# Two transformer blocks on one core: unread products of constants taken out of the second block and its router

**Profiler page.** One profiled execution on the slowest core, in us unless ns is written; L12 is line 12 of the kernel. 1 busy time (PEld: TensorE's weight loads), 2 busy tenths in 40 slices (PEclk: granted clock), 3 DMA queues, 4 the chain that ended last, 5 costly groups with the idle time before them and its releaser, 6 DMA issues.

```text
span 2287.5 us, 23801 instructions
## 1 busy us (share of the span) xinstructions
PE 1786.9 (78%) x10294; PEld 1012.6 (44%) x10294; DVE 506.2 (22%) x1137; ACT 312.8 (14%) x740; POOL 53.8 (2%) x93
## 2 busy tenths in 40 slices
PE   7999999999999999998656666566665656666666
PEld 4877785877785677553212222121222212222212
DVE  3254322154322354642000000000100000000001
ACT  1123401123411022320000000000000000000001
POOL 1000000000003000100000000000000000000000
PEclk9999999999999999999778778777877878887777
DMA  9674453454463424389999999999999999999996
GB/s 330 200 237 174 163 169 105 169 191 173 170 214 128 149 93 148 124 330 399 427 429 426 427 428 428 427 427 430 426 428 428 427 428 425 429 428 428 427 428 275
DMA packets 126367, 714.31 MB, mean 312 GB/s; under 512 B 11561, under 2 KB 16233, under 8 KB 96447
## 3 DMA queue, kind: packets, MB, share of 16 engines
q1 hardware_dynamic: 117840, 698.12, 75.2%
q10 hardware_dynamic: 6151, 8.77, 1.2%
q0 software_dynamic: 2272, 5.90, 1.1%
HBM read 708.95 MB, written 3.80 MB: 312 GB/s over the span
## 4 chain that ended last, share of the span: by engine, by line
PE 50%; DMA 45%; DVE 2%; SPq 1%; ACT 1%; issue 1%; POOL 0%; DVEq 0%; ACTq 0%; POOLq 0%
DMA arena<-in_w_up_dram 22%; DMA arena<-in_w_down_dram 21%; PE banks L871 14%; PE banks L2707 5%; PE banks L1857 4%; PE banks L937 4%; PE banks L1862 3%; PE banks L945 2%; PE banks L2739 2%; PE banks L2747 2%; DMA arena<-in_w_mods_dram 2%; PE banks L1001 1%; PE banks L1029 1%; PE banks L1011 1%; PE banks L957 1%
## 5 line engine op out<-in xcount | busy, mean ns | idle before, releaser
L2707 PE MATMUL banks<-arena 128*32 128x512 f32 (+2 forms) x3072 | 421.6, 687 | 327.0 <-DMA arena<-in_w_up_dram 327.0
L2707 PEld LDWEIGHTS banks<-arena 128*32 128x32 f32 x3072 | 132.2, 132 | 585.7 <-issue 582.5
L871 PE MATMUL banks<-arena 128*128 128x256 f32 x1536 | 343.0, 380 | 0.0
L871 PEld LDWEIGHTS banks<-arena 128*128 128x128 f32 x1536 | 288.1, 190 | 40.5 <-issue 3.7
L2739 PE MATMUL banks<-arena 128*32 128x512 f32 x1280 | 206.0, 795 | 91.8 <-DMA arena<-in_w_down_dram 91.8
L2739 PEld LDWEIGHTS banks<-arena 128*32 128x32 f32 x1280 | 44.5, 133 | 227.6 <-DMA arena<-in_w_down_dram 127.4
L2835 DVE SCALAR_TENSOR_TENSOR arena<-arena,banks 64x512 f32<-64x512 f32 (+1 forms) x48 | 30.5, 634 | 516.4 <-ACT arena L2758 515.4
L2758 ACT ACTIVATE arena<-banks 64x512 f32<-64x512 f32 (+1 forms) x48 | 26.6, 554 | 819.9 <-PE banks L2707 818.5
L1857 PE MATMUL banks<-arena 128*128 128x256 f32 x512 | 113.6, 380 | 1.4 <-DVE arena L2271 0.7
L1857 PEld LDWEIGHTS banks<-arena 128*128 128x128 f32 x512 | 96.1, 190 | 16.1 <-issue 3.8
L2842 DVE COPY arena<-banks 128x512 f32<-128x512 f32 x16 | 11.1, 691 | 347.5 <-PE banks L2748 347.5
(11 more groups left out here) (346 smaller groups left out, 1655.2 us busy)
## 6 DMA issues: line engine op xcount, KB each, us to landing
arena<-in_w_gate_dram SPq DMA_DIRECT2D x60, 2752.0 KB, 35.9
arena<-in_w_up_dram SPq DMA_DIRECT2D x60, 2752.0 KB, 32.7
arena<-in_w_down_dram SPq DMA_DIRECT2D x64, 2048.0 KB, 31.3
arena<-in_w_in_dram SPq DMA_DIRECT2D x68, 1024.0 KB, 8.3
arena<-in_w_mods_dram SPq DMA_DIRECT2D x48, 1024.0 KB, 7.4
arena<-in_w_down_dram SPq DMA_DIRECT2D x32, 1024.0 KB, 27.1
arena<-in_w_out_dram SPq DMA_DIRECT2D x12, 1024.0 KB, 5.1
arena<-in_w_gate_dram SPq DMA_DIRECT2D x8, 1376.0 KB, 11.4
```

The lines of the kernel that those rows point to most:

```text
L871: mm = pe.matmul(b[:, i * S:i * S + S], w, rhs[:, kt, :], start=kt == 0, stop=kt == 7)
L2707: mm = pe.matmul(bank[pc][32 * g:32 * g + 32, 0:w_], xsT[:, kt, CAP * e4:CAP * e4 + CAP], (wg if g < 2 else wu)[:, c:c + w_], start=kt == ...
```

**Old kernel.**

| | us |
|---|---|
| median of three runs (2291.1 to 2293.22) | 2291.82 |
| profiled execution | 2289.33 |
| its span | 2287.5 |
| TensorE busy | 1786.9 (78%) |
| VectorE busy | 506.2 (22%) |
| ScalarE busy | 312.8 (14%) |
| mean DMA rate | 312 GB/s |

**Reference program.**

```python
def second_block(x, ...):
    h = modulate(rms_norm_2(x, g_pre1[l]), sh1, sc1)
    hc = modulate(rms_norm_2(ctx, g_pre1[l]), sh1c, sc1c)
    qn, kn, vn, qh, zf, zb, ih, gh = split_cols_2(h @ w_in[l])
    qn_c, kn_c, ... = split_cols_2(hc @ w_in[l])
    na_o = neighbourhood_attention(...)
    hg_o = hgrn2_readout(...)
    mix = jnp.concatenate([na_o, hg_o], axis=-1) @ w_out[l]
    x = x + gt1 * rms_norm_2(mix, g_post1[l])
    h2 = modulate(rms_norm_2(x, g_pre2[l]), sh2, sc2)
    x = x + gt2 * rms_norm_2(ec_moe(h2, w_router[l], w_gate[l], w_up[l], w_down[l]), g_post2[l])

def ec_moe(h, w_router, w_gate, w_up, w_down):      # 16 experts, cap = 32
    aff = jax.nn.softmax(h @ w_router, axis=-1)
    gate, idx = lax.top_k(jnp.swapaxes(aff, 1, 2), cap)
    xs = h[idx]
    hid = jax.nn.silu(xs @ w_gate) * (xs @ w_up)
    y = (hid @ w_down) * gate
    ...                                             # summed back into the tokens
```

**Change tried.** It leaves out the calls of `turn_over` in the second block's job list, between that list and the attention, in the router, and between the router's softmax and the gathers. In the profile one product of `turn_over` is two instructions of line 756; 34 of that line's 56 go. Those of the first block (4 in each layer) and those in the last expert (3) stay.

```diff
             def job(j, quarters=WHOLE):
                 kind, n, loads = JOBS2[j]
                 b = bank2(j)
-                if kind in ("cT", "tkc", "tk") and 0 in quarters:
-                    turn_over(pe, SB[0], {("cT", 1): 1, ("cT", 3): 2, ("tkc", 0): 2, ("tk", 0): 1}.get((kind, n), 0))
                 if 0 in quarters:
                     pe.wait_ge(reader(L2, j), free(L2, j))
...
             for j in range(FILL2):
                 job(j)
-            turn_over(pe, SB[0], 4)
             pe.wait_ge(turned2.sem, turned2.at(0, 4))
...
                     mm.then_inc(xt_done.sem, xt_done.up())
-                if t == 0:
-                    turn_over(pe, OB, 1)
                 for kt in range(8):
...
             for t in range(2):
-                if t == 1:
-                    turn_over(pe, bank[0], 1)
                 pe.wait_ge(aff_ready.sem, aff_ready.at(0, t + 1))
                 pe.transpose((SB[1], TB)[t][0:NE, 0:P], aff[:, t, :], ident).then_inc(rows_ready.sem, rows_ready.up())
-            turn_over(pe, bank[0], 5)
             pe.wait_ge(ranked.sem, ranked.at(0, 1))
```

**Predicted.** TensorE was taken to bound the kernel up to the first expert's buffer release, then the weight stream; 2 x 2.5 + 2 x 0.33 x 2.2 - 0.4 = 6 us slower gave 2297.8 us, range 2293 to 2303.

**Outcome.** The kernel needs nearly the same time, 0.34% more.

| | before | after |
|---|---|---|
| median, us (nine runs each) | 2291.1 | 2298.44 |
| lowest to highest, us | 2288.86 to 2293.22 | 2296.89 to 2301.11 |
| ratio, 95% interval | | 1.0034 [1.0025, 1.0043] |

A forecast was written before the change was run, and what follows sets the result against it.

The forecast's parts named there:

- removing them gives back almost nothing: Whole change: the 34 unread products, about 17 us of busy TensorE, lie in waits for other engines, hardly any on the path.
- the pair ahead of the router's products: Router: the only removed unread products that can give time back, about 0.4 us.
- the clock falls before the first projections: Before the 64 products at 726.71 us: a likely clock fall, entered in the sum at 2.5 us.
- it falls in the 6 idle us before the gathers: Before the gathers at 1037.22 us: a likely clock fall after 6 idle us, entered at 2.5 us.
- the 1.00 of 1033 to 1036: Router, before the gathers: full clock while only unread products run, taken as their keeping it up, so gathers start at full clock.
- a delay is passed on one for one: Up to the first expert's products releasing a weight buffer: whatever delays TensorE delays the end by the same amount.
- The wait ahead of the attention at 802 us: Shorter gap at 802 us: clock falls perhaps one time in three, entered as 0.33 x 2.2 us.
- The other uncertain wait, at 743 us: Shorter gap at 743 us: clock falls perhaps one time in three, entered as 0.33 x 2.2 us.

**Why the prediction was right.**

The main cause: the unread products ran inside waits for VectorE and ScalarE and kept TensorE's clock at 2.4 GHz or, ahead of the gathers, brought it back to that. Without them it stood at 1.2 GHz in three places, behind the waits ahead of the first projections and of the attention, and from the router's second half through the gathers, and the work there took up to twice as long. All of them together (34 in the profile) were worth 7.3 us (2291.1 to 2298.44 us). With the products made 16 columns wide and left in place the kernel took 2298.43 us, the same as without them. In what follows, "behind" is how much later the same instruction starts in the trace after than in the trace before.

That removing them gives back almost nothing was right. The 64 projections at 726.71 us waited 0.70 us for VectorE, and at 727.85 us they now wait 2.38. The attention's first products wait for VectorE's rotation in the kernel after; in the kernel before the unread products ended some 0.1 us behind that rotation, and the start moved from 3.69 us behind to 3.60. Only the pair ahead of the router's products gave something, 0.55 us (4.45 behind to 3.90), where 0.4 was forecast.

That the clock falls before the first projections, at 2.5 us, was right in place and size: the 64 projections took 16.60 us instead of 14.05, a loss of 2.55.

That it falls in the 6 idle us before the gathers, again at 2.5 us, was right in what it does to the gathers, but not in the place of the fall. In the kernel after the clock was down from 1030 us on, in the router, before that wait began. In the kernel before it fell in the router too: it reads 0.62 from 1028 to 1030 us and 0.68 from 1030 to 1033. The prediction read the 1.00 of 1033 to 1036 as a clock that had been kept up; in fact the unread products at 1030.45 us ran partly at the lower rate (5.18 us, against 4.46 with the second block's products left out, where the clock did not fall there) and brought it back. Left out, nothing raised it in time: the gathers took 3.78 us instead of 2.15, and with the first expert's products behind them 1.92 us were lost up to the release of the first buffer (5.48 behind to 7.40). With only the products ahead of the gathers left out (five in the program, ten in the profile), these two stages took 3.78 and 3.61 us, 2.7 more than before, and the kernel 2293.59 us against 2290.86.

That a delay is passed on one for one was right too, but for 0.5 us (6.49 behind to 5.99): at 860 us the chain of the kernel before runs through a transfer of weights, and that of the kernel after does not. With the second block's products left out and the router's kept, the kernel took 2295.49 us against 2290.86, although over 200 us of work lie between. The transfers were dry for about 6 us ahead of the release instead of 3, as their first loads start with the scan's end, 4.45 us late, and the next buffer came free 7.40 us late. From there to the end the delay stayed, within 0.1 us, or grew by up to 1.9 us, in all five changed kernels' traces.

Other terms of the sum were mis-sized, and they nearly cancel: some 6.3 us were found up to the first buffer's release, where 6 were forecast. That the sum came so close is in part luck. The wait ahead of the attention at 802 us was given one chance in three at 2.2 us; it does fall, and costs 2.9 (by the chain of waits the first scores take 2.08 us instead of 1.06, and the 16 products behind them 5.53 instead of 3.65). The other uncertain wait, at 743 us, does not fall: the 64 products behind it took 14.05 us as before, after a wait of 1.55. And two changes of the clock were not in the sum at all. The router's products for the second tile ran at half the clock, 3.60 us instead of 1.96, and cost 1.2 us on the path (4.17 behind at their start, 5.39 at the next transpose). In the scan a fall that the kernel before had was gone, which gave 1.5 us back (5.99 to 4.45).

What stays open: the two traced executions differ by 9.1 us in span, the medians by 7.3. Of the 9.1 us, 1.14 stand there before the changed code, and 1.7 come after the release, 0.8 of them where the first down products took 3.64 us instead of 2.86. Both lie within the spread of the runs, 4.2 to 4.4 us for either kernel. With the second block's products alone left out the trace has a loss of 2.9 us up to the release, where the median is 4.6 us longer; the rest is not explained. Each kernel has one trace, so it was not shown that every execution has each fall; but over the six traces the first projections, the attention's first products and the gathers are slow in all kernels without the wide products ahead of them, and in no other.

**What to carry to other kernels.**

Products that nobody reads aren't waste by themselves: look at what follows the wait that they fill. Where a TensorE-bound stage, or one whose end releases a transfer, comes behind a wait for another engine, a filler as long as the wait cost next to nothing here, and saved some 2.5 to 3 us in each of three places. It need not hold the clock up all the time: ahead of the gathers it was enough that it had brought the clock back when the wait ended. To price such a filler, compare the granted clock in the stretch behind the wait and the same products' time at either clock, and then follow the delay to see whether anything absorbs it before the end.

**What the runs showed of the hardware.**

Narrow products did not hold the clock up. The same 34 products with 16 columns each, weight loads and all, let it fall in the three stages where it fell with none at all. The router's own products are 16 columns wide too: with the router's wide products left out and the second block's kept, they took 3.60 us for the second tile, with 0.20 us of waiting ahead of them; where the pair of wide products ahead of the first tile's was there they took 1.96, and with that pair 16 columns wide 2.44. So the clock can fall while the profile counts TensorE as busy: in the kernel after it was busy for 5.69 of the 6 us before the fall at 1030 us, in the last four of them with products of 16 and 128 columns.

The fall in the scan went with the second block's groups, which lie over 150 us ahead of it. In the three traces that have these groups at full width the clock reads 0.83 over ten microseconds of the scan, in the three without them 1.00. The stretch in the kernel before, in the kernel with the router's groups gone, and in the kernel after:

```profile
960.00:970.00 10.00, 7.55 (x50) 4.71 (x48) 3.89 (x16) 2.11 (x4) 0.00 (x0) 0.83 0.04 2
```

```profile
959.00:969.00 10.00, 7.55 (x50) 3.88 (x46) 4.12 (x16) 1.77 (x3) 0.00 (x0) 0.83 0.00 0
```

```profile
966.00:976.00 10.00, 7.55 (x66) 4.84 (x66) 4.61 (x19) 2.14 (x4) 0.00 (x0) 1.00 0.19 46
```

TensorE is busy for 7.55 us in each and gets through 50, 50 and 66 products. The waits for VectorE in this part of the scan are the same, 2.45, 1.43 and 1.43 us in the kernel before and in the kernel after. So the same waits brought a fall in one trace and none in another. What decides it was not tested, and with one trace of each kernel it may be chance.
